# Recurrent layer: one convolution tap and the squared decay move from VectorE to ScalarE

## The chip, the cores and the metric

The kernel runs as one launch on the eight cores of one Trainium2 chip. The cores have roles: core 0 computes the last 128 of the 1024 prompt tokens (its recurrent state needs all 1024), core 2 the middle 384, core 4 the first 512, cores 1, 5 and 6 the sample groups; cores 3 and 7 idle. No core waits for another. The metric is the device time in microseconds (us) of the slowest core, here core 0. Engines: PE is TensorE, DVE VectorE, ACT ScalarE, POOL GpSimd, SP the engine that issues most transfers.

## The reference, cut to what matters

A decoder step of two layers. The change touches the second, "odd" layer only:

```python
def odd_layer(x, h0, conv_buf, ln, w_in, conv_w, conv_b, w_a, b_a, w_x, b_x, lam, w_out):
    u, gate = jnp.split(rmsnorm(x, ln) @ w_in, 2, axis=-1)
    full = jnp.concatenate([conv_buf.astype(u.dtype), u], axis=1)
    xc = conv_b
    for tap in range(CONV_W):                                   # CONV_W = 4
        xc = xc + full[:, tap:tap + T] * conv_w[tap]
    new_buf = full[:, T:]
    xb = xc.reshape(B, T, RNN_BLOCKS, RNN_BW)                   # 10 blocks of 128 channels
    r = jax.nn.sigmoid(einsum('btnc,ncd->btnd', xb, w_a) + b_a)
    i = jax.nn.sigmoid(einsum('btnc,ncd->btnd', xb, w_x) + b_x)
    log_a = -LRU_C * r * jax.nn.softplus(-lam)                  # LRU_C = 8
    a = jnp.exp(log_a)
    b = jnp.sqrt(-jnp.expm1(2.0 * log_a)) * (i * xc)
    _, h = lax.associative_scan(_lru_combine, (a, b), axis=1)   # h = a * h_before + b
    y = (h * jax.nn.silu(gate)) @ w_out
    return x + y, h[:, -1], new_buf
```

## The kernel before, in words

Everything that the change touches is in `recur_and_out` (L2939), the recurrent layer of the prompt cores, and its helper `decay_rates` (L2922). Channels lie on the 128 partitions, tokens on the free axis; the 1280 channels are ten blocks n of 128. Each engine has an instruction stream of its own, run in order, and the streams meet at semaphores. On core 0 one block goes as follows.

PE, `inputs(n)`: the input projection u of the block, 48 matmuls of 512 tokens (8 chunks of the model width, three products of high and low parts, two halves of the tokens) into one of two PSUM buffers `pu`. It needs the weight parts that POOL makes (`w_low`) and the buffer given back by ACT (`u_kept`). Then `gates(n - 1, (0,))`: 6 matmuls for the r gate of the block before, from the high and low part of xc; `gate(n)`: 16 small matmuls for the output gate z; `gates(n - 1, (1,))`: 6 more for the i gate. The gate products go through the two halves of one PSUM tile `pg`, each to be given back by ACT's sigmoid (`g_kept`) before PE uses it again. Once the projections are done, PE multiplies the outputs yT of the finished blocks by the output weights, beside the gates of block 9.

ACT, in this order: `keep(n + 1)` copies u out of PSUM to `up`, behind three zero columns; `decay(n)` makes the sigmoids r and i from PSUM (with the sigmoid of z between), then th = tanh(c r), loads the table of Exp and makes a = exp(-2c r), where c is half the block's decay rate; `high(n + 1)` rounds xc to its high part; `root(n)` loads the table of Sqrt, takes the root of DVE's b, and loads Sigmoid's table again with a one-element operation.

DVE, in this order: `convolve(n + 1)` makes xc from four taps over `up` (L3251 with the bias, then three times L3254) and keeps the last three columns of `up` (L3252); `scan(n)` waits for a (`a_made`), squares it into b (L3267), makes b = (b + 1) th (L3268; this is 1 - a squared), i = i xc (L3271), the gated z (L3272), the low part of the next block's xc (`low(n + 1)`, recorded at the helper's L196), then b = root times i (L3277), the scan over the tokens (L3278), the last column (L3279) and yT (L3280). There are two buffers each of xc, i and a, but one of b, th and r.

POOL makes the high and low weight parts of the projection (L3055 and L196) and of the gates (L3059 and L196), two blocks ahead; it starts when PE has finished the projection that used the buffer. SP issues the weight transfers in the order of the blocks.

The layer begins on DVE with small operations for the decay rates (L2924 to L2936), of which the two rows of `rates` are the scales of Exp and Tanh; then come `convolve(0)` and `low(0)`, for which PE waits. The call of the steps on ACT and DVE, in order:

```python
                for n in range(RB):          # ACT (L3227)
                    if n + 1 < RB:
                        keep(n + 1)
                    decay(n)
                    if n + 2 < RB:
                        high(n + 1)
                    root(n)
```

Of the kernel before, what the change touches and what calls it, by code (L numbers as in the profile page):

```python
# [10 lines left out]
ALU = mybir.AluOpType  # L11
ACT = mybir.ActivationFunctionType
# [3 lines left out]
P = 128  # L16
# [34 lines left out]
RB = DR // P  # L51
CW = 4
# [2869 lines left out]
def decay_rates(dve, step, lam, t1, t2, t3, rates):  # L2922

    step(dve, dve.tensor_scalar(t2[:, :], t1[:, :], 2.0, None, ALU.add))  # L2924
    step(dve, dve.reciprocal(t2[:, :], t2[:, :]))
    step(dve, dve.tensor_tensor(t1[:, :], t1[:, :], t2[:, :], ALU.mult))
    step(dve, dve.tensor_tensor(t2[:, :], t1[:, :], t1[:, :], ALU.mult))
    step(dve, dve.tensor_scalar(t3[:, :], t2[:, :], 1 / 19, 1 / 17, ALU.mult, ALU.add))
    for m in (15, 13, 11, 9, 7, 5, 3, 1):
        step(dve, dve.tensor_tensor(t3[:, :], t3[:, :], t2[:, :], ALU.mult))  # L2930
        step(dve, dve.tensor_scalar(t3[:, :], t3[:, :], 1 / m, None, ALU.add))
    step(dve, dve.tensor_tensor(t3[:, :], t3[:, :], t1[:, :], ALU.mult))
    step(dve, dve.tensor_scalar(t2[:, :], lam, -1.0, 0.0, ALU.mult, ALU.max))
    step(dve, dve.scalar_tensor_tensor(out=t3[:, :], in0=t3[:, :], scalar=2.0, in1=t2[:, :], op0=ALU.mult, op1=ALU.add))
    step(dve, dve.tensor_scalar(rates[:, 0, :], t3[:, :], -8.0, None, ALU.mult))
    step(dve, dve.tensor_scalar(rates[:, 1, :], t3[:, :], 8.0, None, ALU.mult))  # L2936


def recur_and_out(c, d, x, odd, odd_ps, w_late, first, own):  # L2939
# [5 lines left out]
    SEQ = c.seq  # L2945
    HIST = CW - 1
    J = 2
    N = SEQ // J
# [7 lines left out]
    with ExitStack() as ctx:  # L2956
# [11 lines left out]
        wax = c.sb(ctx, "rg_wax", [P, RB, 2, P])  # L2968
        wax_h = c.sb(ctx, "rg_wax_high", [P, RB, 2, P], F32R)
        vecs = c.sb(ctx, "rg_vecs", [P, RB, 8])  # L2970
        rates = c.sb(ctx, "rg_rates", [P, 2, RB])
        t1, t2, t3 = (c.sb(ctx, f"rg_t{i}", [P, RB]) for i in range(3))
        xo = None if split_gate else c.sb(ctx, "x_own", [P, KC, own])
        warm = c.sb(ctx, "rg_warm", [P, 1])
# [30 lines left out]
        with nc.Block() as block:  # L3005
# [170 lines left out]
            @block.scalar  # L3176
            def _(act):
                step = c.act_steps
                for n in range(odd.ahead, len(odd.pieces)):
                    odd.make_high(act, n)  # L3180
                act.wait_ge(vecs_in, 16)
                step(act, act.activation(t1[:, :], vecs[:, :, 7], ACT.Abs))
                act.activation(t1[:, :], t1[:, :], ACT.Exp, scale=-1.0).then_inc(expd, 1)

                def keep(n):
                    act.wait_ge(u_made, n + 1)
                    if n >= 1:
                        act.wait_ge(conv, n)
                    act.activation(up[:, HIST:].rearrange("p (j m) -> p j m", j=J), pu[n % 2][:, :, 0:N], ACT.Copy).then_inc(u_kept, 1)

                def decay(n):

                    if n >= 2:
                        act.wait_ge(y_made, n - 1)
                    for g, dst in enumerate((r[:, :], ig[:, n % 2, :])):
                        for j in range(J):
                            e = 2 * J * n + J * g + j
                            act.wait_ge(g_made, e + 1)
                            act.activation(dst[:, N * j:N * j + N], pg[:, e % 2, 0:N], ACT.Sigmoid,
                                           bias=vecs[:, n, 5 + g:6 + g]).then_inc(g_kept, 1)  # L3200
                        if g == 0:
                            act.wait_ge(z_made, n + 1)
                            act.activation(sg[:, n % 2, :], pz[:, n % 2, 0:own], ACT.Sigmoid)
                    act.wait_ge(g_kept, 2 * J * n + J)

                    if n >= 1:
                        act.wait_ge(b_in, n)
                    act.activation(th[:, :], r[:, :], ACT.Tanh, scale=rates[:, 1, n:n + 1])
                    act.activation(a[:, n % 2, :], r[:, :], ACT.Exp, scale=rates[:, 0, n:n + 1]).then_inc(a_made, 1)

                def high(n):
                    act.wait_ge(conv, n + 1)

                    if n >= 1:
                        act.wait_ge(g_made, 2 * J * n)
                    split_high(act, xch[:, :], xc[:, n % 2, :]).then_inc(c_high, 1)

                def root(n):
                    act.wait_ge(b_in, n + 1)
                    act.activation(b[:, :], b[:, :], ACT.Sqrt).then_inc(b_rooted, 1)  # L3220

                    act.activation(warm[:, :], c.ones[:, 0:1], ACT.Sigmoid)

                keep(0)
                high(0)
                act.wait_ge(rated, 1)
                for n in range(RB):  # L3227
# [7 lines that stand above are left out]
            @block.vector  # L3235
            def _(dve):
                step = c.dve_steps
                if not split_gate:
                    dve.tensor_copy(xo[:, :, :], x[:, :, own_at:]).then_inc(own_kept, 1)
                    dve.wait_ge(own_kept, 1)  # L3240
                for n in range(odd.ahead, len(odd.pieces)):
                    odd.make_low(dve, n)
                step(dve, dve.memset(up[:, 0:HIST], 0.0))
                dve.wait_ge(expd, 1)
                decay_rates(dve, step, vecs[:, :, 7], t1, t2, t3, rates)
                dve.sem_inc(rated, 1)

                def convolve(n):
                    out_ = xc[:, n % 2, :]
                    dve.wait_ge(u_kept, n + 1)  # L3250
                    step(dve, dve.tensor_scalar(out_, up[:, 0:SEQ], vecs[:, n, 0:1], vecs[:, n, 4:5], ALU.mult, ALU.add))  # L3251
                    step(dve, dve.tensor_copy(cb[:, n, :], up[:, SEQ:]))  # L3252
                    for k in range(1, CW):
                        last = dve.scalar_tensor_tensor(out=out_, in0=up[:, k:k + SEQ], scalar=vecs[:, n, k:k + 1], in1=out_,  # L3254
                                                        op0=ALU.mult, op1=ALU.add)
                        if k < CW - 1:
                            step(dve, last)
                    last.then_inc(conv, 1)

                def low(n):  # L3260
                    dve.wait_ge(c_high, n + 1)
                    split_low(dve, xcl[:, :], xc[:, n % 2, :], xch[:, :]).then_inc(c_low, 1)

                def scan(n):
                    a_, i_ = a[:, n % 2, :], ig[:, n % 2, :]
                    dve.wait_ge(a_made, n + 1)
                    step(dve, dve.tensor_tensor(b[:, :], a_, a_, ALU.mult))  # L3267
                    dve.scalar_tensor_tensor(out=b[:, :], in0=b[:, :], scalar=1.0, in1=th[:, :], op0=ALU.add, op1=ALU.mult)\  # L3268
                       .then_inc(b_in, 1)
                    dve.wait_ge(conv, n + 1)  # L3270
                    step(dve, dve.tensor_tensor(i_, i_, xc[:, n % 2, :], ALU.mult))  # L3271
                    step(dve, dve.tensor_tensor(sg[:, n % 2, :], sg[:, n % 2, :], pz[:, n % 2, 0:own], ALU.mult))  # L3272
                    dve.sem_inc(z_gated, 1)
                    if n + 2 < RB:
                        low(n + 1)
                    dve.wait_ge(b_rooted, n + 1)
                    step(dve, dve.tensor_tensor(b[:, :], b[:, :], i_, ALU.mult))  # L3277
                    step(dve, dve.tensor_tensor_scan(h[:, :], a_, b[:, :], 0.0, ALU.mult, ALU.add))  # L3278
                    step(dve, dve.tensor_copy(hs[:, n:n + 1], h[:, SEQ - 1:SEQ]))  # L3279
                    dve.tensor_tensor(yT[:, n, :], h[:, own_at:], sg[:, n % 2, :], ALU.mult).then_inc(y_made, 1)  # L3280

                convolve(0)
                low(0)
                for n in range(RB):
                    if n + 1 < RB:
                        convolve(n + 1)
                    scan(n)
                dve.wait_ge(res_in, 16)
                for t in range(own_tiles):
                    dve.wait_ge(o_made, t + 1)  # L3290
                    dve.tensor_tensor(res[:, t, :], out_ps[t][:, :, :].rearrange("p a n -> p (a n)"), res[:, t, :], ALU.add)\
                       .then_inc(o_summed, 1)
# [254 lines left out]
```

## Time and profile before

| | us |
|---|---|
| runs before: median of 3 (lowest to highest) | 881.15 (881.06 to 884.23) |
| the profiled execution: its own time | 886.29 |
| its span on core 0, from first to last instruction | 884.4 |
| span of core 2, the next | 861.9 |
| busy on core 0: PE, DVE, ACT, POOL | 796.3, 514.7, 408.0, 190.8 |

The profile is of one execution; its own time lies 1.9 us over its span and 5.1 us over the median of the runs. Busy times are over the whole span of both layers and say little of the recurrent layer, which on core 0 begins at about 680 us and runs to the end; its rows are read from the timeline of that stretch. Matmul durations in the timeline overlap, so PE's pace is read from the distance of starts.

### The profile page before, as it was taken

The page shows a single profiled execution, that of the slowest core. Times are in us where ns is not written, and L with a number is a line of the kernel's source. Part 1 is how long each engine was busy: PE and PEld are TensorE (multiplying, and loading weights), DVE is VectorE, ACT ScalarE, POOL GpSimd, SP SyncE. Part 2 cuts the span into 40 slices and gives each one's busy share as a digit, 9 for nine tenths or more (in the row PEclk, how much of TensorE's full clock was granted, in tenths as well). Part 3 has the DMA queues.
Part 4 walks back from the last instruction along what each step waited for, and adds up shares of the span by engine and source line. Part 5 has one row for each costly group of instructions (what it writes and reads, how often), then busy time and mean ns, then how long its engine had stood idle before and what let it go on. Part 6 is the DMA issues. An engine that isn't in the chain of part 4 may idle for free. (4 is left out here: it accounts for less than half of the span.)

```text
span 884.4 us, 11507 instructions; the slowest of 8 cores (24.9 to 884.4 us)
## 1 busy us (share of the span) xinstructions
PE 796.3 (90%) x4444; PEld 630.9 (71%) x4444; DVE 514.7 (58%) x797; ACT 408.0 (46%) x635; POOL 190.8 (22%) x193
## 2 busy tenths in 40 slices
PE   4999999999996677997999998799998799898994
PEld 3878898667795556896666666578886588787751
DVE  5441302662202684997666666644325879999984
ACT  5540114772222442666544554434225167776772
POOL 2410000000002332343113222422000724345000
PEclk9999999999998676999999999989999999999997
DMA  8941314103116300000300000074222513112330
GB/s 275 297 83 35 90 45 134 48 26 99 62 62 237 110 7 21 19 13 11 133 1 1 2 1 1 3 237 143 76 73 84 139 49 95 48 48 84 132 119 28
DMA packets 57104, 70.08 MB, mean 79 GB/s; under 512 B 5058, under 2 KB 42322, under 8 KB 57042
## 3 DMA queue, kind: packets, MB, share of 16 engines
q1 hardware_dynamic: 52722, 62.25, 22.7%
q10 hardware_dynamic: 4320, 7.02, 2.1%
q8 instruction: 36, 0.59, 0.3%
q14 instruction: 26, 0.21, 0.1%
HBM read 56.26 MB, written 13.00 MB: 78 GB/s over the span
## 5 line engine op out<-in xcount | busy, mean ns | idle before, releaser
L496 PE MATMUL l_pz<-l_w_even_high,l_x_even_high 128*128 128x512 f32 (+2 forms) x256 | 95.1, 372 | 13.3 <-DVE l_w_even_low L196 11.8
L2740 PE MATMUL l_rg_u<-l_x_odd_high,l_rg_w_parts 128*128 128x512 f32 x320 | 101.2, 391 | 3.4 <-DVE l_x_odd_low L196 3.3
L496 PE MATMUL l_pz<-l_w_even_low,l_x_even_high 128*128 128x512 f32 (+2 forms) x256 | 92.9, 363 | 0.0
L496 PE MATMUL l_pz<-l_w_even_high,l_x_even_low 128*128 128x512 f32 (+2 forms) x256 | 92.7, 362 | 0.0
L924 PE MATMUL l_scores<-l_KT,l_QT 96*128 96x512 f32 (+3 forms) x192 | 74.3, 514 | 1.8 <-ACT l_KT L1070 1.8
L2740 PEld LDWEIGHTS l_rg_u<-l_x_odd_high,l_rg_w_parts 128*128 128x128 f32 x320 | 60.1, 188 | 17.2 <-DVE l_x_odd_low L196 4.5
L496 PEld LDWEIGHTS l_pz<-l_w_even_high,l_x_even_high 128*128 128x128 f32 x256 | 48.9, 191 | 23.0 <-DVE l_x_even_low L196 11.1
L1269 POOL TENSOR_SCALAR l_att_diag<-l_ident,l_att_rden 128x128 f32<-128x128 f32 x64 | 37.9, 605 | 118.5 <-DVE l_att_rden L1327 116.0
L2740 PE MATMUL l_rg_u<-l_x_odd_low,l_rg_w_parts 128*128 128x512 f32 x160 | 62.3, 390 | 0.0
L771 POOL TENSOR_TENSOR l_ga<-l_ga,l_out_norm 128x512 f32<-128x512 f32 x8 | 10.1, 1273 | 229.5 <-DMA l_cqk<-mid_l_cqk 229.5
L196 DVE TENSOR_TENSOR l_w_even_low<-l_w_even,l_w_even_high 128x512 fp32r<-128x512 f32 (+2 forms) x40 | 23.7, 620 | 57.8 <-ACT l_w_even_high L191 57.8
L1288 ACT ACTIVATE l_pr<-l_scores,l_score_maxima 128x896 f32<-128x896 f32 (+7 forms) x64 | 47.1, 739 | 20.8 <-DVE l_score_maxima L935 20.0
L496 PEld LDWEIGHTS l_pz<-l_w_even_high,l_x_even_low 128*128 128x128 f32 x256 | 48.9, 191 | 6.2
L496 PEld LDWEIGHTS l_pz<-l_w_even_low,l_x_even_high 128*128 128x128 f32 x256 | 49.1, 192 | 5.4
L924 PEld LDWEIGHTS l_scores<-l_KT,l_QT 96*128 96x128 f32 x192 | 32.3, 191 | 28.0 <-issue 26.6
L1297 ACT ACTIVATE l_prT<-l_att_pt 128x512 f32<-128x512 f32 x43 | 25.7, 598 | 53.8 <-PE l_att_pt L1224 53.8
L1224 PEld LDWEIGHTS l_att_pt<-l_ident,l_pr 128*128 128x128 f32 x288 | 33.9, 143 | 18.9 <-ACT l_pr L1288 11.4
L191 ACT ACTIVATE l_w_even_high<-l_w_even 128x512 fp32r<-128x512 f32 (+2 forms) x40 | 21.7, 571 | 53.6 <-PE l_pz L476 37.9
L934 DVE TENSOR_REDUCE l_score_maxima<-l_scores 128x1 f32<-128x896 f32 (+7 forms) x44 | 45.3, 1031 | 1.5
L1224 PE MATMUL l_att_pt<-l_ident,l_pr 128*128 128x128 f32 x288 | 40.0, 278 | 5.7 <-ACT l_pr L1288 5.7
L1241 PE MATMUL l_att_po<-l_prT,l_VB 128*64 128x128 f32 x576 | 41.1, 280 | 3.1 <-DVE l_big L1317 3.1
L476 PE MATMUL l_pz<-l_x_even_high,l_w_even_high 128*128 128x512 f32 x128 | 41.3, 404 | 2.5 <-DVE l_w_even_low L196 1.9
(269 smaller groups left out, 1812.0 us busy)
## 6 DMA issues: line engine op xcount, KB each, us to landing
l_w_even<-in_w_in_even SPq DMA_DIRECT2D x24, 256.0 KB, 3.7
l_out_w_raw<-in_w_in_odd SPq DMA_DIRECT2D x10, 512.0 KB, 5.2
l_out_w_raw<-in_w_out_even SPq DMA_DIRECT2D x8, 512.0 KB, 5.1
l_out_res<-in_x_p SPq DMA_DIRECT2D x8, 512.0 KB, 4.4
mid_l_x_mid<-l_out_y SPq DMA_DIRECT2D x8, 512.0 KB, 2.9
l_qm<-in_x_p SPq DMA_DIRECT2D x6, 512.0 KB, 8.7
l_cqk<-mid_l_cqk SPq DMA_DIRECT2D x8, 336.0 KB, 5.9
l_wu<-in_w_in_odd SPq DMA_DIRECT2D x5, 512.0 KB, 6.4
```

Source lines behind the costliest of these rows:

```text
L191: return act.activation(high, whole, ACT.Copy)
L196: return dve.tensor_tensor(low, whole, high.bitcast(F32), ALU.subtract)
L476: mm = pe.matmul(z[:, j, 0:n], w, x[:, k, t0:t0 + n], start=(k == 0 and part == 0), stop=(k == KC - 1 and part == 2))
L496: mm = pe.matmul(z[:, 0, 0:n], x[:, k, i * P:(i + 1) * P], w[:, m % PARTS, 0:n], start=(k == 0 and part == 0), stop=(k == KC - 1 and part ...
L924: mm = pe.matmul(scores_of(ps, i)[:, e, a:a + w], QT[:, h + e, i * P:(i + 1) * P], KT[:, h + e, a:a + w], start=True, stop=True)
L934: c.dve_steps(dve, dve.tensor_reduce(mx[:, at], scores, X, ALU.max))
L1224: mm = pe.transpose(pt[at % 2][:, b - lo, :], pr[:, n % 2, b * P:(b + 1) * P], c.ident[:, :])
L1241: mm = pe.matmul(out[w, p, :], VB[:, j, head * VD:(head + 1) * VD], prT[:, n % 4, b, :], start=(j == 0), stop=(j == i), skip_group_check=True)
L1269: last = pool.tensor_scalar(diag[:, g % 2, e, :], c.ident[:, :], rden[:, m:m + 1], None, ALU.mult)
L1288: ex = act.activation(pr[:, n % 2, e * L:(e + 1) * L], heads(n)[:, e, :], ACT.Exp, bias=mx[:, m:m + 1], accum_out=den[:, m:m + 1])
L1297: act.activation(prT[:, n % 4, lo:hi, :], pt[at % 2][:, 0:hi - lo, :], ACT.Copy).then_inc(kept_act, 1)
L2740: mm = pe.matmul(out, w[:, k, :], x[:, k, ts], start=(k == 0 and part == 0), stop=(k == KC - 1 and part == 2))
```

## The change

`decay_rates` gets a third row of rates, twice the (negative) scale of Exp. In `keep`, ACT reads u in PSUM a second time and writes the tap of the current token with the bias to xc, by an Identity with scale and bias per partition; `u_kept` is signalled after it, and the xc buffer is waited for through the z gating of the block two before. In `decay`, ACT makes the squared decay into b as a second Exp of r with the new scale; it waits until the preceding scan has released b (`y_made`), and `a_made` is signalled after it. `convolve` has three taps left, and the three last columns of `up` are kept behind the first; `scan` starts with L3268.

```diff
@@ decay_rates
     step(dve, dve.tensor_scalar(rates[:, 1, :], t3[:, :], 8.0, None, ALU.mult))
+    if rates.shape[1] > 2:
+        step(dve, dve.tensor_scalar(rates[:, 2, :], t3[:, :], -16.0, None, ALU.mult))
@@ recur_and_out
-        rates = c.sb(ctx, "rg_rates", [P, 2, RB])
+        rates = c.sb(ctx, "rg_rates", [P, 3, RB])
@@ keep(n)
-                    act.activation(up[:, HIST:].rearrange("p (j m) -> p j m", j=J), pu[n % 2][:, :, 0:N], ACT.Copy).then_inc(u_kept, 1)
+                    act.activation(up[:, HIST:].rearrange("p (j m) -> p j m", j=J), pu[n % 2][:, :, 0:N], ACT.Copy)
+                    if n >= 2:
+                        act.wait_ge(z_gated, n - 1)
+                    act.activation(xc[:, n % 2, :].rearrange("p (j m) -> p j m", j=J), pu[n % 2][:, :, 0:N], ACT.Identity,
+                                   bias=vecs[:, n, 4:5], scale=vecs[:, n, HIST:CW]).then_inc(u_kept, 1)
@@ decay(n)
-                    act.activation(a[:, n % 2, :], r[:, :], ACT.Exp, scale=rates[:, 0, n:n + 1]).then_inc(a_made, 1)
+                    act.activation(a[:, n % 2, :], r[:, :], ACT.Exp, scale=rates[:, 0, n:n + 1])
+                    if n >= 1:
+                        act.wait_ge(y_made, n)
+                    act.activation(b[:, :], r[:, :], ACT.Exp, scale=rates[:, 2, n:n + 1]).then_inc(a_made, 1)
@@ convolve(n)
-                    step(dve, dve.tensor_scalar(out_, up[:, 0:SEQ], vecs[:, n, 0:1], vecs[:, n, 4:5], ALU.mult, ALU.add))
-                    step(dve, dve.tensor_copy(cb[:, n, :], up[:, SEQ:]))
-                    for k in range(1, CW):
+                    for k in range(HIST):
                         last = dve.scalar_tensor_tensor(out=out_, in0=up[:, k:k + SEQ], scalar=vecs[:, n, k:k + 1], in1=out_,
                                                         op0=ALU.mult, op1=ALU.add)
-                        if k < CW - 1:
+                        if k < HIST - 1:
                             step(dve, last)
+                        if k == 0:
+                            step(dve, dve.tensor_copy(cb[:, n, :], up[:, SEQ:]))
@@ scan(n)
-                    step(dve, dve.tensor_tensor(b[:, :], a_, a_, ALU.mult))
```

## Rows read from the trace of the kernel before

**Rows 1.** Spans and mean granted TensorE clock of the two longest cores.
```profile
core 0: 884.4 us, clock 0.954
...
core 2: 861.9 us, clock 0.947
```

**Rows 2.** Waits of 660 to 885: who waited <- for whom: us, times, longest.
```profile
DVE l_rg_b L3267 <- ACT l_rg_a L3209: 10.8, 4, 5.4
...
PE l_rg_g L3126 <- DVE l_rg_xc_low L196: 12.9, 6, 6.0
```

**Rows 3.** DVE timeline (start, us, what): L3267 of blocks 0, 6 and 7.
```profile
718.32 1.23 DVE L3267 TENSOR_TENSOR l_rg_b<-l_rg_a 128x1024 f32<-128x1024 f32 x1 [5.38 <-ACT l_rg_a L3209]
...
821.95 1.22 DVE L3267 TENSOR_TENSOR l_rg_b<-l_rg_a 128x1024 f32<-128x1024 f32 x1
...
836.41 1.23 DVE L3267 TENSOR_TENSOR l_rg_b<-l_rg_a 128x1024 f32<-128x1024 f32 x1 [0.29 <-ACT l_rg_a L3209]
```

**Rows 4.** PE timeline: first gate products of blocks 0, 1, 4, 8; u of 6.
```profile
707.62 0.79 PE L3126 MATMUL l_rg_g<-l_rg_xc_high,l_rg_wax_high 128*128 128x512 f32 x1 [5.98 <-DVE l_rg_xc_low L196]
...
724.82 0.40 PE L3126 MATMUL l_rg_g<-l_rg_xc_high,l_rg_wax_high 128*128 128x512 f32 x1
...
776.14 0.40 PE L3126 MATMUL l_rg_g<-l_rg_xc_high,l_rg_wax_high 128*128 128x512 f32 x1
...
780.74 0.39 PE L2740 MATMUL l_rg_u<-l_x_odd_high,l_rg_w_parts 128*128 128x512 f32 x1
...
791.40 0.39 PE L2740 MATMUL l_rg_u<-l_x_odd_high,l_rg_w_parts 128*128 128x512 f32 x1
...
842.89 0.40 PE L3126 MATMUL l_rg_g<-l_rg_xc_high,l_rg_wax_high 128*128 128x512 f32 x1
```

**Rows 5.** DVE groups of 660 to 885 (xcount | busy, mean ns | idle before).
```profile
L3267 DVE TENSOR_TENSOR l_rg_b<-l_rg_a 128x1024 f32<-128x1024 f32 x10 | 12.2, 1221 | 10.8 <-ACT l_rg_a L3209 10.8
...
L3251 DVE TENSOR_SCALAR l_rg_xc<-l_up,l_rg_vecs 128x1024 f32<-128x1024 f32 x10 | 12.0, 1201 | 0.1
...
L2936 DVE TENSOR_SCALAR l_rg_rates<-l_rg_t 128x10 f32<-128x10 f32 x1 | 0.2, 173 | 0.0
```

**Rows 6.** ACT groups of the same stretch.
```profile
L3222 ACT ACT_TABLE_LOAD x10 | 12.8, 1283 | 0.2
...
L3208 ACT ACTIVATE l_rg_th<-l_rg_r,l_rg_rates 128x1024 f32<-128x1024 f32 x10 | 11.4, 1141 | 0.0
```

**Rows 7.** ACT timeline, one block: from keep (L3189) to the next keep.
```profile
776.34 1.03 ACT L3189 ACTIVATE l_up<-l_rg_u 128x1024 f32<-128x1024 f32 x1 [1.04 <-PE l_rg_u L2740]
...
777.27 1.25 ACT L3199 ACTIVATE l_rg_r<-l_rg_g,l_rg_vecs 128x512 f32<-128x512 f32 x2
...
780.23 1.39 ACT L3199 ACTIVATE l_rg_i<-l_rg_g,l_rg_vecs 128x512 f32<-128x512 f32 x2 [1.54 <-PE l_rg_g L3126]
...
783.97 1.15 ACT L3209 ACTIVATE l_rg_a<-l_rg_r,l_rg_rates 128x1024 f32<-128x1024 f32 x1
...
787.48 1.06 ACT L191 ACTIVATE l_rg_xc_high<-l_rg_xc 128x1024 fp32r<-128x1024 f32 x1 [2.36 <-DVE l_rg_xc L3254]
...
792.36 1.01 ACT L3189 ACTIVATE l_up<-l_rg_u 128x1024 f32<-128x1024 f32 x1
```

**Rows 8.** DVE timeline of the same block: low half, first tap, L3268.
```profile
774.30 1.23 DVE L196 TENSOR_TENSOR l_rg_xc_low<-l_rg_xc,l_rg_xc_high 128x1024 fp32r<-128x1024 f32 x1
...
781.98 0.88 DVE L3251 TENSOR_SCALAR l_rg_xc<-l_up,l_rg_vecs 128x1024 f32<-128x1024 f32 x1
...
788.62 1.22 DVE L3268 SCALAR_TENSOR_TENSOR l_rg_b<-l_rg_b,l_rg_th 128x1024 f32<-128x1024 f32 x1
```

**Rows 9.** DVE timeline of block 0: first tap, low half.
```profile
695.33 1.60 DVE L3251 TENSOR_SCALAR l_rg_xc<-l_up,l_rg_vecs 128x1024 f32<-128x1024 f32 x1
...
705.39 2.17 DVE L196 TENSOR_TENSOR l_rg_xc_low<-l_rg_xc,l_rg_xc_high 128x1024 fp32r<-128x1024 f32 x1 [1.12 <-ACT l_rg_xc_high L191]
```

**Rows 10.** POOL timeline at block 0.
```profile
703.27 3.20 POOL L196 TENSOR_TENSOR l_rg_w_parts<-l_out_w_raw,l_rg_w_parts 128x1024 fp32r<-128x1024 f32 x1
```

## The prediction, as put on record before the changed kernel ran

> **What bounds the kernel now.** I read the spans of the cores first, then the waits and the groups of the last 225 us, then the timelines of the four engines over one block of the recurrent layer. Core 0 ends last by 22.5 us [rows 1], so only its path counts unless it gains more than that. The reader is to see in the waits of its last layer that DVE waits for the decays (L3267 for L3209) only four times, 10.8 us in all, while PE waits 12.9 us at six gate products for DVE's low half [rows 2]. DVE is therefore the bound between the layer's two ends: its L3267 comes at 718.32 in block 0 and at 821.95 in block 6, so one DVE loop takes 103.63 / 6 = 17.27 us [rows 3]. The next loop, in which POOL makes no weights any more, takes 14.46 us with 0.29 us of waiting [rows 3], so 14.17 us are DVE's own work and about 3.1 us per block are DVE held up by POOL.
>
> PE's own work per block is shorter. Call T the start of a block's first gate product. At T = 776.14 PE waited for nothing; gate products and z lead to the next input projection 4.60 us later, and its 48 matmuls start from 780.74 to 791.40, that is 0.227 us apart and 10.89 us in all: 15.49 us per block [rows 4]. The eight intervals from the gates of block 0 (707.62) to those of block 8 (842.89) took 135.27 us, 16.91 each [rows 4].
>
> **The change, part by part.**
>
> *DVE loses two operations per block*, the first tap (mean 1.20 us) and the square (1.22 us) [rows 5]. The loop of 17.27 us becomes 14.85. A first tap that POOL hardly holds takes 0.88 us [rows 8]; taking that and 1.25 for the square leaves 15.14. Both are below PE's 15.49.
>
> *ACT gains the tap from PSUM.* No row shows an Identity with two per-partition operands. From below the Copy of the same tile from PSUM takes 1.03 us and occupies 0.93 until the next start [rows 7]; from above two sigmoids of its halves from PSUM with a bias take 1.39 [rows 7]. A scale operand costs about 0.08 (Tanh 1.14 with one [rows 6], the Copy of xc 1.06 without [rows 7]), so I take 1.03 + 2 x 0.08 = 1.18. A gain is excluded, since nothing is taken from ACT. It stands between keep and the first sigmoid. Its cover is ACT's wait of 1.54 us for the second gate pair [rows 7]: r starts at T + 1.13, its first half ends at T + 1.8 and now at T + 2.94, and PE's second pair, six matmuls by 0.227 ahead of T + 4.60, starts at T + 3.24. So PE still finds its PSUM buffer free and the i sigmoids still start at T + 4.09. At 1.39 it just fits as well (T + 3.15). Beyond that each further 0.1 us moves PE by 0.1.
>
> *ACT gains the second Exp*, 1.15 us like the first [rows 7], no table load between them. The first ends at T + 8.98 (783.97 + 1.15 - 776.14 [rows 7]), so the decays are ready at T + 10.1. Behind it on ACT stand the high half, the root with its two loads, and the next keep: 792.36 - 787.48 = 4.88 us [rows 7], hence ACT is free at T + 15.0 and is wanted at T + 15.49 + 0.20. Slack 0.7 us. The root inside waits for DVE's L3268, 1.22 us after T + 10.1 [rows 8], and would start only at T + 12.4: no wait.
>
> *DVE meets that.* From the end of the low half (775.53) to L3268 (788.62) lie 13.09 us [rows 8], now 13.09 - 0.88 - 1.25 = 10.96. The rest of the loop, 17.27 - 13.09 = 4.18 us, lies from L3268 to the end of the next low half. With L3268 at T + 10.1 that half ends at T + 14.3, 1.2 us before PE wants it at T + 15.49; DVE is back at L3268 at T + 14.3 + 10.96 = next T + 9.8, before ACT's T + 10.1. So the order after is PE, then ACT (0.7 us spare), then DVE (0.3 us spare against ACT).
>
> *The new waits.* The tap waits for the gating of the block two before, which DVE did ahead of the low half, some 2.5 us before T; behind it on ACT are the sigmoids and behind them PE. The second Exp waits for the end of the preceding scan, since b is one buffer; DVE began the tap behind that scan at T + 5.84 (781.98 [rows 8]) and will be 0.6 us earlier, against T + 8.98 for the Exp. Each costs nothing now; if DVE fell behind by over 3 us both would bind. PSUM of u is given back 1.18 us later, a whole block before PE writes it again: nothing. The third rates instruction adds 0.17 us [rows 5] and its hand-over, 0.2 in all, once, before block 0.
>
> *Block 0.* Its first tap took 1.60 us on DVE just behind the rates [rows 9]; ACT now makes it while DVE computes them. With 0.2 for the rates the start of the gates moves by -1.4 at most. From the other side: POOL's weight split runs from 703.27 for 3.20 us, to 706.47 [rows 10], and DVE's low half, begun at 705.39, ends at 707.56, 1.09 us after POOL [rows 9]; it was held, not slowed, and if POOL ends at the same time the gates move by 0. But DVE's last tap ended only some 1.1 us before the low half began, at 704.3 (the idle time in [rows 9]), beside POOL's first microsecond, which was then held itself; with DVE earlier POOL is earlier too. I take -1.0.
>
> **The sum.** Block 0: -1.0. Intervals: the first stays 17.20 (724.82 - 707.62 [rows 4]; its matmuls behind a wait of 5.98 last 0.79 against 0.40), the other seven fall to 15.49, together 125.6 against 135.27: -9.6. The end, where blocks 8 and 9 run as a chain of ACT and DVE: an Exp of 1.15 for a square of 1.25, twice: -0.2. Together -10.8 on a span of 884.4 and an own time of 886.29 us, so 873.6 and 875.5. That execution stands 0.6% above the median of the runs, 881.15; the saving is taken in microseconds: 870.3. Core 2 at 861.9 does not take over.
>
> **The rivals.**
> 1. *The DVE loop keeps the end.* For: its margin under PE rests on POOL's holds staying at 3.1 us. With the tap gone, POOL's operations meet additions with two tensor inputs, and 1.1 us more would make a loop of 14.85 to 15.14 into about 16.1. Seven intervals by 0.6 more are +4.3, and PE's matmuls behind one longer wait last longer as in block 0 (17.20 - 15.49, +1.7 once): 876.3. Against: PE-paced blocks have already the phase of the block read here.
> 2. *More goes*: block 0's wait gets short enough that its gate products run at the short duration, 17.20 becomes 15.5: 868.6. Against: the wait only falls from 5.98 to about 5.
> 3. *Slower: the Identity is not in Sigmoid's table.* Then one load before it and one behind, 1.28 us each as every load beside the root [rows 6], delay r by 2.57 + 1.18 at every block: its first half ends at T + 5.5, PE's second pair waits 2.3 us for its buffer, and a block takes 17.8. As the interval was 16.91, this decides from 1.4 us of delay beyond the cover. Eight intervals: 7 x 17.8 + 17.2 + 2.3 = 144.1 against 135.27, with -1.2 from the two ends +7.6: 888.8. Against: the Copy in the same place runs without a load of its own [rows 7]. The Trainium skill (ScalarE: Activation LUTs, Table sets) says cheap functions such as copy and identity are in every set; by that rule this rival falls.
> 4. *An even trade*: DVE and ACT work as one chain (decays, L3268, root, L3277), so what DVE gives up the chain gets back: 1.18 + 1.15 on ACT for 1.20 + 1.22 on DVE, 0.1 us per block, with the two ends -2.0: 879.1. For: ACT's spare time is only 0.7 us. Against: DVE's taps and ACT's root run beside each other in the rows, and PE is behind neither. The Trainium skill (ScalarE: Activation LUTs, Rules for kernel authors) advises VectorE for multiply and add; by that rule the trade would not pay, while the rows have the two engines about even per operation.
>
> **Chances.** Forecast 0.62 (868.5 to 872.5), rival 1 0.20, rival 2 0.06, rival 3 0.06, rival 4 0.06. About 0.5% (4.4 us) is what a measurement tells from no change: faster means below 876.7. Rival 1 lies at the border and gives 0.16 to faster and 0.04 to same: faster 0.84, same 0.10, slower 0.06. The range 866.5 to 877.5 holds the forecast, rival 2 and most of rival 1.
>
> **What would show it.** Right: gate products of consecutive blocks 15.5 us apart with no PE wait for the low half after block 0; DVE waiting about 0.3 us for L3209 in every block; Identity near 1.18 us and no table load beside the three of a block; i sigmoids 4.1 us behind T; gates of block 0 about 1 us earlier. Wrong: PE waits at the gates (rival 1), table loads at the new line (rival 3), i sigmoids later than T + 4.1 (the Identity's cover gone), or another core ending last.

## The result, and the profile after

The changed kernel takes 873.02 us, the median of 4 runs (872.31 to 874.3); the kernel before took 882.69 on the same chip (881.06 to 886.68). The ratio is 0.9885, with a 95% interval from 0.9847 to 0.9924: a gain clear of the noise. Measured again later it was 873.56 against 884.84, ratio 0.9873 [0.9848, 0.9899]. Ratios here and below leave out two runs at a lower granted clock (one of e1, 924.3 us, and one of the kernel before, 911.78 us), which the medians beside them contain. The forecast was 870.3, with a range of 866.5 to 877.5.

The cores after (span, mean granted clock): core 0 still ends last, by 23.6 us, where it was 22.5 [rows 1].

```profile
core 0: 871.3 us, clock 0.957
...
core 2: 847.7 us, clock 0.957
```

The waits of 715 to 825 us in the kernel after (who waited <- for whom: us in total, times, longest) answer to [rows 2]:

```profile
POOL l_rg_w_parts L3057 <- PE l_rg_u L2740: 57.1, 6, 15.8
DVE l_rg_b L3276 <- ACT l_rg_b L3218: 10.8, 2, 7.4
ACT l_up L3191 <- PE l_rg_u L2740: 5.4, 7, 0.8
ACT l_rg_i L3205 <- PE l_rg_g L3128: 3.1, 7, 0.4
```

What is missing is the reading: no row has PE waiting for DVE's low half. PE is now waited for, by POOL and ACT, and waits for nobody. PE's timeline after, the first gate products of blocks 0, 1, 2 and 8 (start, us, what, [idle before <- releaser]), beside [rows 4]:

```profile
704.42 0.80 PE L3128 MATMUL l_rg_g<-l_rg_xc_high,l_rg_wax_high 128*128 128x512 f32 x1 [5.61 <-DVE l_rg_xc_low L196]
...
721.79 0.39 PE L3128 MATMUL l_rg_g<-l_rg_xc_high,l_rg_wax_high 128*128 128x512 f32 x1
...
737.28 0.39 PE L3128 MATMUL l_rg_g<-l_rg_xc_high,l_rg_wax_high 128*128 128x512 f32 x1
...
830.20 0.39 PE L3128 MATMUL l_rg_g<-l_rg_xc_high,l_rg_wax_high 128*128 128x512 f32 x1
```

From block 1 to block 8 lie 830.20 - 721.79 = 108.41 us, seven intervals of 15.49, the pace that [rows 4] had given for PE alone. The windows of the four stretches (from the layer's first projection product behind the low part of its input to the gates of block 0, to 0.2 us ahead of those of block 1, to those of block 8, and to the end) show which engine is full in each:

```profile
core 0: us, PE busy (x) PEld busy (x) DVE busy (x) ACT busy (x) POOL busy (x), PEclk, DMA share, GB/s
679.43:704.42 24.99, 19.05 (x89) 15.06 (x89) 22.59 (x38) 8.35 (x11) 16.77 (x11) 0.94 0.61 157
704.42:721.60 17.18, 17.18 (x76) 14.48 (x77) 9.47 (x10) 13.27 (x15) 1.79 (x2) 0.89 0.23 61
721.60:830.20 108.60, 108.60 (x535) 91.51 (x533) 101.79 (x85) 99.31 (x112) 42.45 (x24) 1.00 0.28 83
830.20:871.00 40.80, 27.52 (x77) 13.21 (x75) 20.89 (x22) 24.19 (x28) 0.00 (x0) 0.89 0.21 80
```

In the third stretch PE is busy for 108.60 of 108.60 us. ACT's timeline of block 1, T = 721.79, to the next keep (737.48), answers to [rows 7]:

```profile
721.99 1.03 ACT L3191 ACTIVATE l_up<-l_rg_u 128x1024 f32<-128x1024 f32 x1 [0.84 <-PE l_rg_u L2740]
722.91 1.20 ACT L3194 ACTIVATE l_rg_xc<-l_rg_u,l_rg_vecs 128x1024 f32<-128x1024 f32 x1
724.00 1.27 ACT L3205 ACTIVATE l_rg_r<-l_rg_g,l_rg_vecs 128x512 f32<-128x512 f32 x2
...
725.88 1.39 ACT L3205 ACTIVATE l_rg_i<-l_rg_g,l_rg_vecs 128x512 f32<-128x512 f32 x2 [0.44 <-PE l_rg_g L3128]
...
730.67 1.14 ACT L3218 ACTIVATE l_rg_b<-l_rg_r,l_rg_rates 128x1024 f32<-128x1024 f32 x1
...
737.48 1.03 ACT L3191 ACTIVATE l_up<-l_rg_u 128x1024 f32<-128x1024 f32 x1 [0.77 <-PE l_rg_u L2740]
```

DVE's timeline of the same block, the three taps and the first operation on the decays, and the same operation in block 7, where POOL makes no weights any more [rows 3, 8]:

```profile
724.76 3.49 DVE L3261 SCALAR_TENSOR_TENSOR l_rg_xc<-l_up,l_rg_vecs,l_rg_xc 128x1024 f32<-128x1024 f32 x1
...
728.57 3.16 DVE L3261 SCALAR_TENSOR_TENSOR l_rg_xc<-l_up,l_rg_vecs,l_rg_xc 128x1024 f32<-128x1024 f32 x2
731.84 1.23 DVE L3276 SCALAR_TENSOR_TENSOR l_rg_b<-l_rg_b,l_rg_th 128x1024 f32<-128x1024 f32 x1
...
824.75 1.23 DVE L3276 SCALAR_TENSOR_TENSOR l_rg_b<-l_rg_b,l_rg_th 128x1024 f32<-128x1024 f32 x1 [3.42 <-ACT l_rg_b L3218]
```

The taps end at 728.57 + 3.16 = 731.73, the second Exp at 730.67 + 1.14 = 731.81, and DVE goes on at 731.84: no recorded wait, only 0.1 us of gap. In block 7 the wait is 3.42. So of DVE's 15.49 us, 15.49 - 3.42 = 12.07 are its own work and about 3.3 are time held by POOL.

**Where the time went.** Three stretches of the layer on core 0, in us:

| | before | after | difference | forecast |
|---|---|---|---|---|
| first projection product behind the input's low part, to the gates of block 0 | 25.41 | 24.99 | -0.42 | -1.0 |
| eight intervals, gates of block 0 to gates of block 8 | 135.27 | 125.78 | -9.49 | -9.6 |
| gates of block 8 to the last addition | 32.72 | 32.33 | -0.39 | -0.2 |
| sum | 193.40 | 183.10 | -10.3 | -10.8 |

The profiled spans differ by 13.1 us; 2.8 of these lie ahead of the layer, in work that the change doesn't touch and whose end moved between 675 and 683 us over the profiles of this study. The layer's own -10.3 agrees with the ratio (0.0115 x 882.69 = 10.2).

### The profile page after: what moved, and what is told of

Read it like the earlier page. It is cut to its first block and busy times, and to the rows that moved or that the text cites. A ratio compares the mean times of both kernels' runs of the same rounds, so it can differ in the third digit from the quotient of the medians.

```text
span 871.3 us, 11508 instructions; the slowest of 8 cores (23.1 to 871.3 us)
## 1 busy us (share of the span) xinstructions
PE 791.8 (91%) x4444; PEld 629.0 (72%) x4444; DVE 495.0 (57%) x778; ACT 428.9 (49%) x655; POOL 187.4 (22%) x193
## 5 line engine op out<-in xcount | busy, mean ns | idle before, releaser
L3261 DVE SCALAR_TENSOR_TENSOR l_rg_xc<-l_up,l_rg_vecs,l_rg_xc 128x1024 f32<-128x1024 f32 x30 | 58.6, 1953 | 0.9
L771 POOL TENSOR_TENSOR l_ga<-l_ga,l_out_norm 128x512 f32<-128x512 f32 x8 | 10.1, 1268 | 227.4 <-DMA l_cqk<-mid_l_cqk 227.4
```

## The experiments

Each diff is against the changed kernel and is shortened to the operations that matter. "First interval" is from the gates of block 0 to those of block 1, "start" the table's first line (24.99 after).

**One half of the change each.** e1 keeps the tap on ACT and puts the square back on DVE; e2 keeps the second Exp and puts the first tap back on DVE.

```
e1   -  act.wait_ge(y_made, n); act.activation(b, r, ACT.Exp, scale=rates[:, 2, n])
     +  step(dve, dve.tensor_tensor(b[:, :], a_, a_, ALU.mult))
e2   -  act.activation(xc, pu[n % 2], ACT.Identity, bias=..., scale=...)
     +  step(dve, dve.tensor_scalar(out_, up[:, 0:SEQ], vecs[:, n, 0:1], vecs[:, n, 4:5], ALU.mult, ALU.add))
```

> The changed kernel with the squared decay back on DVE; only the tap is made by ACT. Theory A (the slower of DVE's loop and PE's 15.49 us sets the interval of the gates): DVE's loop of 17.27 loses 0.9 to 1.2 and stays the bound at 16.1 to 16.4; six such loops and the shorter block 0 give -6 to -7 us against the kernel before, about 876. Theory B (an even trade in one chain of ACT and DVE): 0 to -1 us, 882. Theory C (all of the gain comes from the tap): -10 us, 873.

> The kernel before with only the squared decay moved to ACT; DVE keeps four taps. Theory A: DVE's loop falls by 1.25 to about 16.0 and stays the bound: -7 us against the kernel before, 875 to 876, nothing in block 0 but the third rates instruction (up to +0.9). Alone the two halves would then give more in sum (-13) than together (-10.3), because together they pass PE's pace. Theory B: 0 us. Theory C: 0 us here, all in the tap.

Measured: e1 878.89 us, ratio 0.9931 [0.9899, 0.9964]; e2 874.23, 0.9897 [0.9861, 0.9933] (before 883.83). In the layer's stretches e1 is worth -0.32 at the start, -3.29 in the intervals and -0.8 at the end, -4.4; e2 +0.19, -7.52 and -1.8, -9.1. Together they would be -13.5, while the whole change gave -10.3. In the intervals the two savings don't add (-10.8 against -9.49), since PE's 15.49 stands below them. Most of the rest is no saving of either half: PE's last output products, behind waits of 3.0 to 3.2 us, took 3.36 us before and 3.38 after, but 2.54 in e1 and 1.96 in e2, with granted clocks of 0.89, 0.89, 0.96 and 1.00 over the last 16 us of the layer. From block 4 to block 7 the intervals are 16.62 in e1, above the 16.1 to 16.4 that were expected, and 15.87 in e2. The groups on DVE of 735 to 815 us show what sets these (columns: count | busy us, mean ns | idle before); first e1, then e2:

```profile
L3258 DVE SCALAR_TENSOR_TENSOR l_rg_xc<-l_up,l_rg_vecs,l_rg_xc 128x1024 f32<-128x1024 f32 x15 | 21.3, 1421 | 0.4
L3284 DVE TENSOR_TENSOR_SCAN l_rg_h<-l_rg_a,l_rg_b 128x1024 f32<-128x1024 f32 x5 | 20.4, 4075 | 0.2
```

```profile
L3259 DVE SCALAR_TENSOR_TENSOR l_rg_xc<-l_up,l_rg_vecs,l_rg_xc 128x1024 f32<-128x1024 f32 x15 | 19.3, 1285 | 0.5
L3282 DVE TENSOR_TENSOR_SCAN l_rg_h<-l_rg_a,l_rg_b 128x1024 f32<-128x1024 f32 x5 | 15.1, 3028 | 0.2
L3284 DVE TENSOR_TENSOR l_yT<-l_rg_h,l_rg_gate 128x128 f32<-128x128 f32 x5 | 10.6, 2124 | 0.2
```

The same window in the kernel after:

```profile
L3261 DVE SCALAR_TENSOR_TENSOR l_rg_xc<-l_up,l_rg_vecs,l_rg_xc 128x1024 f32<-128x1024 f32 x15 | 33.1, 2204 | 0.4
L3286 DVE TENSOR_TENSOR_SCAN l_rg_h<-l_rg_a,l_rg_b 128x1024 f32<-128x1024 f32 x6 | 13.7, 2291 | 0.2
```

A scan takes 2.29 us when POOL is done (block 7 after) and 4.08 in e1; a tap 1.28 and, in the kernel after, 2.20 on average. POOL's hold is no property of one operation: it falls on whichever DVE operation is due when POOL's weights are. Its size per block is the loop less DVE's own work (14.17 before [rows 3], less 0.88 for the tap or 1.22 for the square): e1 16.62 - 13.29 = 3.3, e2 15.87 - 12.95 = 2.9, after 3.3, before 3.1. So taking a tap of mean 1.20 from DVE shortened its loop by 17.27 - 16.62 = 0.65, and a square of 1.22 by 1.40.

**Less work for DVE.** e3 leaves one of DVE's three taps out (k = 0), so that xc lacks one tap.

```
-  for k in range(HIST):
+  for k in range(1, HIST):
```

> The changed kernel with one tap (k = 0) left out of the convolution, so DVE has 1.3 to 1.9 us less per block; that part of the result is missing. Theory A (PE paces the blocks): the distance of the gates of consecutive blocks stays 15.49 us and DVE waits over 1 us for the decays; only block 0, a chain of DVE, gets 1.3 to 2 us shorter, so 871 to 872 against 873. Rival (DVE is still the bound, or ACT waits for it): the distance falls by up to 1.3 us, to 14.2 to 14.9, 863 to 868.

Measured: 869.72 us, ratio 0.9847 [0.9806, 0.9888]. Seven intervals stay at 15.49; DVE now waits for the decays seven times from 725 to 825 us:

```profile
DVE l_rg_b L3276 <- ACT l_rg_b L3218: 13.3, 7, 4.7
```

That settles the pace: PE. The time is lower than the expectation all the same, at two other places. The start is 22.35, 2.64 shorter, and the first interval is 15.58 instead of 17.37. How much of the start is due to the missing tap isn't shown: with nothing taken from DVE the start was 23.58 in e5 and 21.33 in e10. PE's first gate product and the windows of the first two intervals of e3:

```profile
703.26 0.50 PE L3128 MATMUL l_rg_g<-l_rg_xc_high,l_rg_wax_high 128*128 128x512 f32 x1 [2.31 <-DVE l_rg_xc_low L196]
```

```profile
703.26:718.84 15.58, 15.58 (x76) 13.15 (x77) 10.08 (x9) 13.87 (x16) 4.27 (x3) 1.00 0.26 68
718.84:734.33 15.49, 15.49 (x77) 13.05 (x76) 13.70 (x12) 14.12 (x16) 7.07 (x4) 1.00 0.25 68
```

Behind a wait of 2.31 us the granted clock is 1.00, and the gate products take 0.50 and then 0.40; behind 5.61 us, in the kernel after, it is 0.89 on average over the first interval, a mix of the levels 2.4 and 1.2 GHz, and they take 0.80 and then 0.63. There the projection starts 710.89 - 704.42 = 6.47 us behind the first gate product, against 4.60 in a block without a wait [rows 4]: these 1.87 us are the first interval's excess. The length of the wait alone doesn't decide it, as the last section shows.

**More work for ACT, ahead of r or behind it.** e5 makes the Identity twice, to the same place; e10 makes it twice as well, but behind the two sigmoids of r; e9 leaves ACT's work as it is, but for a one-element operation of 0.20 us, and moves a table load: without the one-element Sigmoid at the end of `root` the load of Sigmoid's table falls between tap and r.

```
e5   +  step(act, act.activation(xc, pu[n % 2], ACT.Identity, bias=..., scale=...))
e9   -  act.activation(warm[:, :], c.ones[:, 0:1], ACT.Sigmoid)
e10     if g == 0:
     +      if n + 1 < RB:
     +          tap(n + 1)          # the Identity, twice
            act.wait_ge(z_made, n + 1)
```

> The changed kernel in which ACT makes the tap twice, one behind the other, 1.1 to 1.25 us more per block. Theory A with the cover as predicted: r's first half ends at T + 4.1 instead of T + 2.95 and PE's second gate pair, ready at T + 3.1, waits about 1.0 us; the interval goes from 15.49 to about 16.5, +8 us over eight intervals, 881. Rival (ACT has room, the tap is free at any length up to ACT's spare time): 15.49 to 15.9, 873 to 876.

> The changed kernel without the early load of Sigmoid's table behind the root, so the same load of 1.28 us stands between the tap and the first r sigmoid in every block; ACT does no more work. Theory (the tap's cover ends at T + 3.1, 0.2 us behind r's first half): r's first half ends at T + 4.2, PE's second pair waits about 1.1 us, the interval is 16.5 to 16.7 and the time +8 to +9 against the changed kernel, 881 to 883. Rival (only ACT's sum counts, and it is unchanged): 15.49, 873.

> The changed kernel with the tap made twice, but behind the two r sigmoids instead of ahead of them. Theory: PE's second pair finds its buffer at T + 2.0 and never waits; what is left is ACT's longer sum (about 0.1 us over PE's pace) and DVE, which gets the tap 2.3 us later: 15.5 to 16.0 per interval, 873 to 877. Rival (the second tap costs its length wherever it stands): 16.66 per interval as in the kernel with the tap twice ahead of r, 882.

Measured: e5 882.24 us, ratio 0.9975 [0.996, 0.999] (before 884.84); e9 882.86, 0.9986 [0.9963, 1.0009], and e10 869.55, 0.9856 [0.9821, 0.989] (before 884.53). The intervals are 16.66 in e5, 16.84 in e9 and 15.49 in e10. The waits of 725 to 825 us, first e5, then e9:

```profile
PE l_rg_g L3128 <- ACT l_rg_r L3207: 6.6, 7, 0.9
```

```profile
ACT l_up L3191 <- PE l_rg_u L2740: 14.1, 6, 2.4
...
PE l_rg_g L3128 <- ACT l_rg_r L3205: 6.7, 6, 1.1
```

Here PE's second gate pair waits for ACT's r, whose PSUM buffer it needs. In e9 ACT is idle for 2.35 us ahead of each keep, so it has time left; what costs 1.35 us per block is where the load stands, and not that ACT is full. e10 says the same from the other side: ACT has 1.2 us more work than after and the interval doesn't move. ACT's waits of e10, 720 to 820 us on core 0, show its spare time down to 0.3 a block at most:

```profile
ACT l_up L3191 <- PE l_rg_u L2740: 1.5, 6, 0.3
```

The cover of the tap follows. From keep to r lie 724.00 - 721.99 = 2.01 us after, 3.25 in e5 (+1.24, interval +1.17) and 3.43 in e9 (+1.42, interval +1.35): only 0.07 us of the added time is hidden. e10's total isn't read as a gain: its start was 21.33, though its edit takes no work from block 0, its first interval was 15.59, and in its profile core 2 ended last, at 864.9 against 864.1.

**Less work for PE.** e6 leaves the third product of each gate out (2 of 3, so the gates lose the low part of the weights); e7 does that and leaves DVE's tap k = 0 out as in e3.

```
-  for part, (w, v) in enumerate(((wh, xch), (wh, xcl), (wl, xch))):
+  for part, (w, v) in enumerate(((wh, xch), (wh, xcl))):
```

> The changed kernel with one of the three products of the gates left out (the low part of the gate weights, small in the result), so PE's own pace falls by 4 matmuls, from 15.49 to 14.56 us. Theory A with DVE right behind PE: DVE's loop without a wait, 15.4, becomes the bound, PE waits about 0.8 us for the low half in every block, and the time falls by only 0.5 to 1.5 us, to 872. Rival (PE is far ahead of the others as the bound): 14.56 per interval, -7.5, 865.5.

> The changed kernel with the product of the gates left out as above and also the tap k = 0 (both missing in the result). Theory A: with DVE at about 14 us PE paces at 14.56 with ACT at about 14.5 right behind it: 14.6 to 14.9 per interval, -5 to -7.5 in the intervals and -1.3 to -2 in block 0: 864 to 867. Rival (ACT is the bound behind PE with 15.3 or more): 870 to 872.

Measured: e6 867.65 us, ratio 0.9798 [0.9776, 0.982]; e7 864.05, 0.9765 [0.9746, 0.9783] (before 884.84). The intervals are 15.0 to 15.12 in e6 and 15.0 in e7. Both expectations missed: not 15.4 with DVE as the bound, and DVE's relief brings at most 0.1 us more per block. (The 3.6 us between the two times come mainly from the front: in their profiles e7's start is 22.56 against 25.50 and its first interval 14.66 against 17.49.) Four matmuls fewer, by 0.233, would have given 15.49 - 0.93 = 14.56. The second pair of one block in e7 shows why it is 15.0:

```profile
720.72 0.47 PE L3128 MATMUL l_rg_g<-l_rg_xc_high,l_rg_wax_high 128*128 128x512 f32 x1 [0.16 <-ACT l_rg_r L3205]
```

It starts 3.04 us behind T = 717.68, while after it started 3.10 behind T (724.89) with two matmuls more ahead of it. The next bound below PE's work in e7 is therefore keep, tap and the first r on ACT, not DVE. In e6 PE waits for the same r; there ACT's rounding also waits for DVE's taps, 4.8 us over six blocks, so DVE lies close behind.

**The rates out of the start.** e4 computes the decay rates behind block 0's low half, and ACT waits for them at the first Tanh instead of at the beginning. e8 adds to that a one-element Sigmoid behind `high(0)`, to bring block 0's table load forward.

```
e4   -  decay_rates(...); dve.sem_inc(rated, 1)      # ahead of convolve(0)
        convolve(0); low(0)
     +  decay_rates(...); dve.sem_inc(rated, 1)
     -  act.wait_ge(rated, 1)                        # ahead of block 0
     +  act.wait_ge(rated, 1)                        # ahead of Tanh, n == 0
e8   +  act.activation(warm[:, :], c.ones[:, 0:1], ACT.Sigmoid)
```

> The changed kernel with the small rates operations moved behind the convolution and the low half of block 0 on DVE; ACT waits for the rates at its first Tanh. Theory: PE waited 5.61 us at its first gates only because DVE made the rates first; now the low half is ready before PE ends the projection of block 1, the gates start about 5.5 us earlier, and without the wait the first interval falls from 17.37 to about 15.6: -5.5 to -7.3 against the changed kernel, 866 to 867.5. Rival 1: the rates, 8.9 us on DVE, end after Tanh of block 0 wants them and hold the first scan: -2 to -4, 869 to 871. Rival 2: the first part is bound by PE and weights anyway: 873.

> The kernel with the rates later, and Sigmoid's table loaded on ACT behind the high half of block 0, where ACT waits for PE anyway, instead of between the tap of block 1 and the first sigmoid. Theory: in that kernel PE's second gate pair of block 0 waited 1.12 us for the r sigmoid behind this load; the first interval falls from 16.86 to 15.5, about -1.3 us against it and -7 to -8 against the changed kernel, 864 to 866. Rival (the rates of DVE end at the same time as the first Tanh wants them and hold it): the first scan still waits, the first interval falls but the second grows, 865.6 as without the load moved.

Measured: e4 865.63 us, ratio 0.9804 [0.9774, 0.9834] (before 883.83); e8 866.87, 0.9826 [0.9783, 0.9868] (before 884.53). e4 is better than both kernels; its interval lies wholly below that of the change. Its start is 19.92, so the gates of block 0 come 5.07 us earlier and without a wait, at the short duration (0.39). The first interval is 16.86, not the 15.6 that was expected. The second gate pair of block 0 in e4, and the load it waits behind on ACT:

```profile
699.44 0.47 PE L3128 MATMUL l_rg_g<-l_rg_xc_high,l_rg_wax_high 128*128 128x512 f32 x1 [1.12 <-ACT l_rg_r L3205]
```

```profile
697.31 1.28 ACT L3205 ACT_TABLE_LOAD   x1
```

e8 takes that load away and gains nothing: its start is 18.83 and its first interval 17.95, and 18.83 + 17.95 = 19.92 + 16.86 = 36.78. The gates of block 1 now wait, and Tanh of block 0 waits for the rates; PE and ACT of e8:

```profile
718.72 0.50 PE L3128 MATMUL l_rg_g<-l_rg_xc_high,l_rg_wax_high 128*128 128x512 f32 x1 [2.31 <-DVE l_rg_xc_low L196]
```

```profile
709.26 1.15 ACT L3213 ACTIVATE l_rg_th<-l_rg_r,l_rg_rates 128x1024 f32<-128x1024 f32 x1 [3.01 <-DVEq L3290]
```

The longest chain then seems to be DVE's rates, block 0's decays and DVE's work up to block 1's low half; that is read from these two waits. A shorter chain there, say fewer rates instructions, was not tried; nor was e4 with the tap behind r.

## Why the prediction was right, and where it was not

*The bound.* Right. PE's 15.49 was read from one block of the kernel before and came back in seven intervals, and e3 shows that it is PE's and not DVE's. Rival 1 (DVE keeps the end) falls with that, for this kernel, but narrowly: below PE's 15.49, DVE's own 12.07 us left room for holds of 3.42, and the holds grew from 3.1 to 3.3. The prediction had counted on 0.35 to 0.64 us of room per block and got 0.1; that this was enough is in part luck.

*DVE's loop*, forecast at 14.85 to 15.14, is 12.07 + 3.3 = 15.4. DVE's own work fell by 14.17 - 12.07 = 2.10, as 0.88 + 1.22 say; the group's mean of 1.20 for the tap [rows 5] contained POOL's holds, and these stayed in the loop (3.1 before, 3.3 after). The step "DVE (0.3 us spare against ACT)" therefore failed: DVE's wait for the decays is 0.1 us of gap and not 0.3. It cost nothing: block 2's low half still ends at 734.67 + 1.22 = 735.89, 1.39 us before PE wants it at 737.28. The Trainium skill (SBUF — State Buffer, Who interferes with whom) states that DVE and GpSimd (POOL in the rows) share one pair of ports as an exclusive lock, and that a DVE instruction with two SBUF inputs contends for it with a GpSimd instruction that reads SBUF. The trace agrees: a tap of two inputs lasts 3.49 us while POOL splits and casts, and 1.28 when it doesn't.

*The Identity* at 1.18 us: 1.198 on average, with no table load beside it. These are ACT's groups of the kernel after, from 660 us on:

```profile
L3215 ACT ACT_TABLE_LOAD x10 | 12.8, 1283 | 0.1
L3229 ACT ACT_TABLE_LOAD x10 | 12.8, 1283 | 0.2
L3231 ACT ACT_TABLE_LOAD x10 | 12.8, 1283 | 0.2
L3194 ACT ACTIVATE l_rg_xc<-l_rg_u,l_rg_vecs 128x1024 f32<-128x1024 f32 x10 | 12.0, 1198 | 0.0
L3218 ACT ACTIVATE l_rg_b<-l_rg_r,l_rg_rates 128x1024 f32<-128x1024 f32 x10 | 11.3, 1134 | 0.0
L3191 ACT ACTIVATE l_up<-l_rg_u 128x1024 f32<-128x1024 f32 x10 | 10.3, 1025 | 9.9 <-PE l_rg_u L2740 9.9
L3205 ACT ACT_TABLE_LOAD x1 | 1.3, 1283 | 0.0
```

Ten loads each for Exp, root and Sigmoid, and one at r in block 0: rival 3 falls. What one load ahead of r would have cost was measured by e9: 1.35 us per block, and a time no different from the kernel before. Two operands cost 1198 - 1025 = 173 ns beside the Copy.

*The cover.* The i sigmoids start 4.09 us behind T (725.88 - 721.79), as forecast. The term behind it was mis-sized: the first half of r was put 0.3 us ahead of PE's second pair (T + 2.94 against T + 3.24), with room even for an Identity of 1.39. The pair starts at T + 3.10, and e5 and e9 leave 0.07 us of cover. At 1.39 the tap would have cost about 0.1 us per block.

*The decays* are ready at 731.81 - 721.79 = T + 10.02 (forecast T + 10.1), and ACT waits 0.77 us for the next u (forecast 0.7). The new semaphore waits cost nothing, as argued.

*Rival 4* (an even trade, 879.1) falls, by the time and because the two engines' sums don't add up to one chain: in block 1 DVE's taps (724.76 to 731.73) run beside ACT's sigmoids and exponentials (724.00 to 731.81). The reason given against it was misread, though: neither here nor in the block of [rows 7, 8], where the taps start at 781.98 and are done when ACT rounds xc at 787.48, do they run beside ACT's root, which comes later. The Trainium skill (ScalarE: Activation LUTs, Rules for kernel authors) prefers VectorE for multiply and add. By the operation alone the trace agrees, 0.88 us on DVE against 1.198 on ACT; the move paid all the same, since DVE was full and ACT still has 0.77 us of idle time per block with both operations added.

*Block 0* was forecast at -1.0 and gave -0.42: the term of the sum that missed by most. Two DVE rows and POOL's rows of the kernel after, beside [rows 9, 10]:

```profile
692.43 0.90 DVE L2938 TENSOR_SCALAR l_rg_rates<-l_rg_t 128x10 f32<-128x10 f32 x1
693.48 3.38 DVE L3261 SCALAR_TENSOR_TENSOR l_rg_xc<-l_up,l_rg_vecs,l_rg_xc 128x1024 f32<-128x1024 f32 x1
...
702.19 2.17 DVE L196 TENSOR_TENSOR l_rg_xc_low<-l_rg_xc,l_rg_xc_high 128x1024 fp32r<-128x1024 f32 x1 [1.12 <-ACT l_rg_xc_high L191]
```

```profile
692.26 1.04 POOL L3057 CAST l_rg_w_parts<-l_wu 128x1024 fp32r<-128x1024 f32 x1 [3.81 <-DMA l_wu<-in_w_in_odd]
...
700.07 3.21 POOL L196 TENSOR_TENSOR l_rg_w_parts<-l_out_w_raw,l_rg_w_parts 128x1024 fp32r<-128x1024 f32 x1
```

The third rates instruction took 0.90 us, not 0.17, beside POOL's cast, which ends 0.03 us before it does (693.30 and 693.33). The first tap left to DVE then takes 3.38. The low half ends at 704.36, 1.08 us behind POOL's 703.28: the same distance as before (1.09). So the lower of the two bounds in the prediction, no gain as long as POOL ends the stretch, was nearer than the value taken. e1, which has no third rates instruction, gains 0.32 there and e2, which keeps all four taps, loses 0.19. None of these differences is shown to be the edit's: each is read from one profile, and kernels with the same work for DVE in block 0 as after had starts from 21.33 (e10) to 25.50 (e6). Where DVE's first tap began ahead of POOL's cast, in e5 and e10, it took 1.29 and 1.28 us instead of 3.38; the prediction weighed POOL only at the last tap and the low half.

*Rival 2*, a shorter wait for block 0, didn't occur (5.61 us, first interval 17.37). What it describes was seen in e3 and e10, where the wait fell to 2.31 and 0.99 us and the first interval to 15.58 and 15.59.

*The end*: -0.39 against -0.2. The layer's -10.3 against the forecast -10.8 comes from block 0 (0.6 too much), the intervals (0.1) and the end (0.2 too little). Of the 2.7 us between 870.3 and 873.02 these are 0.5; 1.5 are the level of the runs, as the kernel before had a median of 881.15 before and 882.69 beside the change; the remaining 0.6 lies well inside the measured interval.

## What to carry to other kernels

Read the pace of every engine from a block in which it waits for nothing, and expect a saving to end at the next pace: here 17.27 gave way to 15.49, and halves worth 3.3 and 7.5 us in the intervals gave 9.5 together. Take an operation's worth from a row in which no other engine holds it, since a hold stays behind when the operation goes. Work added to an engine with idle time is free only where nobody waits behind it: a second tap cost the interval nothing behind r and 1.17 us ahead of it.

## What the runs showed of the hardware

- POOL's hold on DVE wanders: 2.9 to 3.3 us per block in four kernels, on the scan (4.08 against 2.29), on the product with yT (2.12 against 0.29 in block 7 of the kernel after), on the tap (3.49 against 1.28), on a rates instruction of ten elements (0.90 against 0.17), or, in the kernel before, on the first tap of one input (2.96 beside POOL's split, 0.81 without).
- A wait of PE can have a second price. After 5.2 to 5.6 us of idling (after, e1, e2, e6) the gate products took about 0.80 and 0.63 us, with a granted clock of 0.89 over the interval of the kernel after of 17.4 us; after 2.31 us (e3, e5, e7) they took 0.50 and 0.40, and in e3 the clock was 1.00.
- The length of a wait alone doesn't tell whether that price is paid. In the kernel before, blocks 3 and 6 both waited 2.31 us; block 3's gate products then took 0.79 and 0.63, with a granted clock of 0.66 over the 4.7 us up to its second gate pair, and block 6's 0.50 and 0.40 at 1.00. At the layer's end, behind 3.00 us of idling each, the last output products took 3.38 after and 1.96 in e2. What decides between the two stays open.

```profile
759.08 0.79 PE L3126 MATMUL l_rg_g<-l_rg_xc_high,l_rg_wax_high 128*128 128x512 f32 x1 [2.31 <-DVE l_rg_xc_low L196]
...
810.78 0.50 PE L3126 MATMUL l_rg_g<-l_rg_xc_high,l_rg_wax_high 128*128 128x512 f32 x1 [2.31 <-DVE l_rg_xc_low L196]
```
